# A small product of zeros ahead of each panel in the loop of the FFNs, in six forms

**Profile.** One profiled execution on the slowest core, in us unless ns is written; L12 is line 12 of the kernel. 1 busy time (PEld: TensorE's weight loads), 2 busy tenths in 40 slices (PEclk: granted clock), 3 DMA queues, 4 the chain that ended last, 5 costly groups with the idle time before them and its releaser, 6 DMA issues.

```text
span 2640.0 us, 53973 instructions
## 1 busy us (share of the span) xinstructions
PE 2517.6 (95%) x22898; PEld 2459.5 (93%) x22898; DVE 1795.7 (68%) x2279; ACT 1252.5 (47%) x1468; POOL 229.7 (9%) x258
## 2 busy tenths in 40 slices
PE   7999749999999899999999999999999999999998
PEld 7999749999999889999999999999999998999998
DVE  5988966556456665556566668986667557986655
ACT  5444444334566653344334346575334335665433
POOL 5000350003000100000000000600000000320000
PEclk9999879999999999999999999999999999999999
DMA  5553014554677735535555554434555554444553
GB/s 211 190 186 114 18 63 165 188 189 155 186 175 175 180 118 184 191 125 186 183 183 178 188 183 146 152 128 171 196 191 178 189 189 143 146 146 152 183 182 120
DMA packets 65837, 430.73 MB, mean 163 GB/s; under 512 B 8288, under 2 KB 11360, under 8 KB 15904
## 3 DMA queue, kind: packets, MB, share of 16 engines
q1 hardware_dynamic: 58864, 410.30, 43.5%
q0 software_dynamic: 6000, 17.46, 4.5%
q10 hardware_dynamic: 832, 0.92, 0.1%
HBM read 426.45 MB, written 1.15 MB: 162 GB/s over the span
## 4 chain that ended last, share of the span: by engine, by line
PE 89%; DVE 6%; ACT 3%; issue 1%; DMA 0%; DVEq 0%; ACTq 0%
PE psum L1988 26%; PE psum L1990 26%; PE psum L1989 26%; DVE w_lo L1311 1%; PE psum L2021 1%; ACT w_hi L839 1%; PE psum L2090 1%; PE psum L2184 1%; PE psum L2147 1%; PE psum L2325 1%; PE psum L2114 1%; PE psum L2313 1%; PE psum L2303 0%; DVE h L1344 0%; PE psum L2073 0%
## 5 line engine op out<-in xcount | busy, mean ns | idle before, releaser
L1988 PE MATMUL psum<-h_hi,w_hi 128*128 128x256 f32 x4320 | 1220.3, 282 | 24.4 <-DVE h_lo L1349 15.1
L1990 PE MATMUL psum<-h_hi,w_lo 128*128 128x256 f32 x4320 | 1212.5, 281 | 0.0
L1989 PE MATMUL psum<-h_lo,w_hi 128*128 128x256 f32 x4320 | 1212.1, 281 | 0.0
L839 ACT ACTIVATE w_hi<-raw 128x2048 fp32r<-128x2048 f32 x387 | 740.5, 1914 | 878.7 <-PE psum L1990 878.7
L1311 DVE TENSOR_TENSOR w_lo<-raw,w_hi 128x2048 fp32r<-128x2048 f32 x387 | 886.1, 2290 | 392.1 <-ACT w_hi L839 392.0
L1988 PEld LDWEIGHTS psum<-h_hi,w_hi 128*128 128x128 f32 x4320 | 816.6, 189 | 33.7 <-issue 28.7
L1989 PEld LDWEIGHTS psum<-h_lo,w_hi 128*128 128x128 f32 x4320 | 818.0, 189 | 0.7 <-issue 0.5
L1990 PEld LDWEIGHTS psum<-h_hi,w_lo 128*128 128x128 f32 x4320 | 816.0, 189 | 0.0
L1988 PE MATMUL psum<-act_hi,w_hi 128*128 128x256 f32 x1536 | 429.7, 280 | 0.7 <-DVE act_lo L1868 0.7
L1990 PE MATMUL psum<-act_hi,w_lo 128*128 128x256 f32 x1536 | 429.4, 280 | 0.0
L1989 PE MATMUL psum<-act_lo,w_hi 128*128 128x256 f32 x1536 | 429.2, 279 | 0.0
(11 more groups left out here) (327 smaller groups left out, 2393.8 us busy)
## 6 DMA issues: line engine op xcount, KB each, us to landing
raw<-in_panels SPq DMA_DIRECT2D x387, 1024.0 KB, 4.8
arena<-bias_by_distance POOLq DMA_DIRECT2D x32, 384.0 KB, 6.2
x<-in_x SPq DMA_DIRECT2D x1, 1024.0 KB, 5.8
arena<-in_s_cbd POOLq DMA_DIRECT2D x4, 256.0 KB, 3.1
arena<-in_s_b SPq DMA_DIRECT2D x1, 1024.0 KB, 15.3
arena<-in_s_c SPq DMA_DIRECT2D x1, 1024.0 KB, 17.1
hidden<-in_s_cbd POOLq DMA_DIRECT2D x4, 256.0 KB, 2.9
arena<-arena POOLq DMA_DIRECT2D x32, 32.0 KB, 1.9
```

The source lines that it names most:

```text
L839: a.activation(w_hi[:, s, :], raw[:, s, :], ACT.Copy).then_inc(hi_ready, 1)
L1988: t.matmul(o, w[0], xin[0], start=start, stop=False, skip_group_check=True)
L1989: t.matmul(o, w[0], xin[1], start=False, stop=False, skip_group_check=True)
L1990: return t.matmul(o, w[1], xin[0], start=False, stop=stop, skip_group_check=True)
```

**Old kernel.**

| | before |
|---|---|
| median of the runs, us | 2646.8 |
| the profiled execution's own time, us | 2641.91 |
| its span in the profile, us | 2640.0 |
| mean granted TensorE clock | 0.981 |
| PE busy (TensorE matmul) | 2517.6 us, 95% |
| PEld busy (TensorE weight load) | 2459.5 us, 93% |
| DVE busy (VectorE) | 1795.7 us, 68% |
| ACT busy (ScalarE) | 1252.5 us, 47% |
| HBM read | 426.45 MB, 162 GB/s over the span |
| chain that ended last | PE 89%, DVE 6%, ACT 3% |

**Computes.**

```python
D_MODEL, SEQ, D_FF, D_FF_2 = 1024, 256, 2816, 2816

def swiglu(h, w_gate_up, w_down):
    gate, up = jnp.split(h @ w_gate_up, 2, axis=-1)
    return (jax.nn.silu(gate) * up) @ w_down

# first block, 4 times
    h = rms_norm(x, norm_ffn_g[i])
    x = x + swiglu(h, ffn_w_gate_up[i], ffn_w_down[i]).astype(x.dtype)
...
# second block, 2 times
    h = h + 0.5 * swiglu_ffn(rmsnorm(h, norm_ffn1[i]), w_ffn1_in[i], w_ffn1_out[i])
...
    h = h + 0.5 * swiglu_ffn(rmsnorm(h, norm_ffn2[i]), w_ffn2_in[i], w_ffn2_out[i])
```

**Patch.**

`border(k)` issues one matmul whose operands are the tile of zeros, summed into bank 4, so that no value changes. It stands ahead of each of the three panels of a chunk in the loop. Its form turns with the panel and the FFN, and each round of the loop has all six once: 8 FFNs x 5 rounds x 6 = 240 products, 40 of each form. `z` is the tile seen as float32, `zeros` itself is float32r. The forms are float32 128x128 weights with 2 columns (0), float32 with 64 rows and 256 columns (1), float32r with 128 columns (2), float32 with 64 output rows and 128 columns (3), float32r with 2 columns (4), and float32r with 64 columns (5).

```diff
+                def border(k):
+
+                    z = zeros[:, :].bitcast(F32)
+                    form = (k + f) % 6
+                    if form == 0:
+                        t.matmul(bank[4][:, 0:2], z, z[:, 0:2], start=False, stop=True, skip_group_check=True)
+                    elif form == 1:
+                        t.matmul(bank[4][:, 0:S].rearrange("p (a m) -> p a m", a=2), z[0:E, :],
+                                 z[0:E, :].unsqueeze(1).to_broadcast([E, 2, P]), start=False, stop=True, skip_group_check=True)
+                    elif form == 2:
+                        t.matmul(bank[4][:, 0:P], zeros[:, :], zeros[:, :], start=False, stop=True, skip_group_check=True)
+                    elif form == 3:
+                        t.matmul(bank[4][0:E, 0:P], z[:, 0:E], z, start=False, stop=True, skip_group_check=True)
+                    elif form == 4:
+                        t.matmul(bank[4][:, 0:2], zeros[:, :], zeros[:, 0:2], start=False, stop=True, skip_group_check=True)
+                    else:
+                        t.matmul(bank[4][:, 0:E], zeros[:, :], zeros[:, 0:E], start=False, stop=True, skip_group_check=True)
+
                 project(n0, 0, parts=(h_lo_ready, 4 * st["hs"]))
...
                         t.wait_ge(act_ready, i * 2 + (f * FFC + c - 1))
+                        border(3 * c)
                         project(p, 2 * c, i, 6)
+                        border(3 * c + 1)
                         project(p + 1, 2 * c + 1, i, 6)
+                        border(3 * c + 2)
                         down(c - 1, p + 2, i)
```

**After the run.** New time over old: 1.0219, so slower.

| | before | after |
|---|---|---|
| median of the runs, us | 2646.8 (2 runs) | 2703.35 (2 runs) |
| the profiled execution's own time, us | 2641.91 | 2703.95 |
| its span, us | 2640.0 | 2702.1 |
| mean granted TensorE clock | 0.981 | 0.981 |
| PE busy | 2517.6 us | 2583.0 us |

The ratio of after to before is 1.0219, 95% interval 1.0192 to 1.0246: 56.6 us slower, between 51 and 65.

The account below looks back on a forecast made before the run. TensorE was taken to bound the FFNs. Float32 forms at 0.62, 0.52 and 0.50 us and three float32r at 0.06 gave 1.82 us a round, 73 over 40: 2646.8 + 73 = 2720 us; predicted 2718, range 2690 to 2745 us.

Parts of the forecast that it names:

- TensorE bounds the FFNs, so each product's cost reaches the end: Inside an FFN TensorE is busy for all 55 us of 55, so no wait there can hide the new products.
- A switch between float32r and float32 costs 0.41 us: Between panels, each float32 product in the float32r stream pays about 0.41 us for going in and out together.
- the prediction's case for 2695 us: A single float32 product's way in and out overlap: 0.2 us instead of 0.41, 1.2 us a round; within 2% (chance 0.2).
- The size of that price, 0.41 us: In and out of eight float32 records between two panels: 1.27 us less 0.86 for the records, about 0.41.
- A float32 record of 256 columns takes 0.107 us: Each of eight float32 records between two panels takes 0.107 us; a 256-column product's two records add about 0.2 us.
- A short float32r product costs 0.06 us: The three float32r forms of 128, 64 and 2 columns cost 0.06 us each, about half a step, 0.18 together.
- the prediction's case for 2744 us: Short float32r products also break the stream, by some 0.2 us each; no chance of its own was given.
- Nothing is removed: The change only adds products to TensorE's queue and takes none away, so no time was expected back.

**Why the time was forecast about right, by terms that were partly wrong.**

The forecast was 2718 us, and the kernel took 2703.35. The main cause of the measured 56.6 us is two of the six forms. The float32 product on 64 rows costs 0.82 us and the float32 product on 64 output columns 0.56 us, 1.38 of the 1.94 us that a round of the loop gets; 40 rounds of them are 55 us. With those two left out and the other 160 products kept, the kernel took 2648.75 us against 2647.96 before, a ratio of 1.0015 (1.0001 to 1.003).

The steps of the prediction, one by one:

- *TensorE bounds the FFNs, so each product's cost reaches the end.* Right. In a stretch of 55 us inside an FFN of the kernel after, TensorE is busy for 55.00 us. The cost of the products, less the gain of the quick steps below, is 7.6 us for an FFN, and seven of the eight FFNs grew by 7.46 to 7.67.
- *A switch between float32r and float32 costs 0.41 us.* Wrong. This is the step that failed. With both costly forms kept in float32 but put on the whole array, each started 0.12 us behind the product ahead of it, an ordinary step, and the kernel took 2682.7 us (one run). What costs the way in and out is the use of part of the array: 64 rows did so in float32 (step in 0.20 to 0.21 us) and in float32r as well (0.21 us), 64 output columns in float32 only (0.21 us, but 0.12 in float32r). Both long steps, in and out, stand around a single product, so they do not overlap, which was the prediction's case for 2695 us. The row that had suggested the type, four float32 products in a mixer, is of products of 64 rows, which the shape 64*128 in it says. The whole-array float32 product of two columns therefore cost 0.22 us and not 0.50. That 0.22 is its two records alone, which the prediction had at 0.07 to 0.11 us, from a group of two-column records on 64 output columns that took 35 ns each.
- *The size of that price, 0.41 us.* Near the truth for the wrong cause. Over the same product on the whole array, 64 rows cost 0.38 us more (256 columns) and 64 output columns 0.33 (128 columns). Cut to two columns, the two forms still cost 0.50 and 0.41 us, which is 0.28 and 0.18 more than on the whole array; the long steps stayed, so this much of the price does not come with the columns. The Trainium skill, TensorEngine Tiling (Array Packing), Key Properties, says that changing the tiling mode drains the engine. The trace agrees for 64 rows (steps of 0.21 and 0.22 us around the product) and for 64 output columns in float32, and does not for 64 output columns in float32r, which started 0.12 us behind its forerunner; there the measurement decides.
- *A float32 record of 256 columns takes 0.107 us.* Wrong, and the reason why the 64-row product came out at 0.82 us instead of 0.62. The eight records in the mixer took 1.06 us together because they stand on alternate halves of the array's rows and run in pairs. The timeline of before, cut within 10 ns of the start of the first, has two of them already:

```profile
2259.12 0.28 PE L1990 MATMUL psum<-h_hi,w_lo 128*128 128x256 f32 x1
2259.33 0.49 PE L2471 MATMUL psum<-arena 64*128 64x256 f32 x2
```

  Alone and on the whole array, the float32 product of 256 columns cost 0.44 us, two records of some 0.22 us. No run shows a lone float32 record of 256 columns at 0.107 us.
- *A short float32r product costs 0.06 us.* Too low: 0.11 to 0.12, whether it has 2, 64 or 128 columns (and far from the 0.2 us more of the prediction's case for 2744 us). The panel's first product starts as little as 27 ns behind it, but the next step is then 0.20 us (0.17 behind the 128-column one) instead of 0.12: the time is lost one product later. The 27 ns fit the Trainium skill, TensorE: Matmul & The Clock Gate, section "Wait — 56ns, not 53.3ns?", which has the start-to-start floor of small matmuls at about 25 ns.
- *Nothing is removed.* True of the work, but some time came back all the same, 17 us that the prediction put at nothing. The stream of 256-column products has two paces at the same full clock, 117.8 and 113.3 ns a step (851 against 885 products in 100 us). Without the change it mostly keeps the slow one; behind the float32 product of two columns and behind the 64-row one the panel ran at the quick one in 79 of 80 places. Two quick panels a round give 0.42 us, 17 us over 40 rounds. The two-column product sets it, since the panel ahead of it was slow in all 40 places; the 64-row one seems only to keep it: it stood behind a quick panel in the 39 places that it left quick, and behind a slow one in the place that it left slow. That the pace is kept until something breaks in was shown by eight two-column float32 products ahead of the loops, with none inside: four of eight FFNs then ran all 1487 steps behind it at 113.3 ns in the traced execution, and the kernel took 2628.6 us against 2648.0 (ratio 0.9947, 0.9921 to 0.9973).

So 73 us had been forecast for the products and they cost 78, with the terms of a round off in both directions (0.28 us too much for the whole-array float32 product, 0.24 too little for the two on part of the array, 0.16 too little for the three in float32r); 17 us came back; that leaves 61, and the medians differ by 56.6, with an interval of 51 to 65. That the time fell into the range owes something to errors that cancel.

Open: what picks one of the two paces. The whole-array float32 product of two columns set the quick one in all 40 places inside the loops, and in 39 or 40 of 40 in every variant that kept it there; ahead of the loops it did so in four of eight places. The cases differ by 2 ns in the starts around it, and no run took that apart. Why 64 output columns cost the way in and out in float32 and not in float32r was not tried further.

**What to carry to other kernels.**

In a dense stream of matmuls, keep every product on the whole 128x128 array or gather those on part of it: a single float32 one on 64 rows cost 0.50 us with two columns and 0.82 with 256, while four of 256 columns together in a mixer, on alternate halves of the rows, cost 1.27 us, 0.32 each. A short one on the whole array cost 0.11 us (float32r) or 0.22 (float32, two columns). Read the weights' shape in the row before the type, and look whether neighbouring records start together, before a price is taken from a group of several. A step that is 4% longer in one stretch than in another at the same clock and full busy time is worth a look: here 4.5 ns a step were 7 us for an FFN.

**What the runs showed of the hardware that was not expected.**

- TensorE's stream of float32r products of 256 columns runs at 117.8 or 113.3 ns a step, keeps its pace over more than 1,500 products and through waits that cost nothing, and can be moved by one product of zeros. A quick FFN is some 7 us shorter, and the kernel before took 2635 to 2653 us in 19 runs; that the number of quick FFNs makes this spread is likely but not shown, as one execution of it was traced (2641.9 us, one quick FFN of eight).
- A product on 64 rows between products on the whole array has a long step on both sides (0.21 and 0.22 us, not 0.12) in float32 and in float32r: 0.50 us in float32r with 256 columns, 0.82 and 0.50 in float32 with 256 and with 2. One on 64 output columns has them in float32 only: 0.56 us with 128 columns and 0.41 with 2, against 0.11 in float32r with 128.
- A short float32r product costs the same 0.11 to 0.12 us with 2, 64 and 128 columns.
